# A hybrid attention block on eight cores: x tiles in pieces, key weights loaded between own blocks, roundings moved

## The chip, the cores and the metric

One Trainium2 chip, eight cores, one launch of the same program on each. The metric is device time in microseconds (us) of the slowest core. Each core has TensorE (PE, matrix products), VectorE (DVE), ScalarE (ACT), GpSimd (POOL) and SyncE (SP), which here issues all DMA transfers; they run side by side, each in its own program order, and wait for one another through semaphores.

## The reference

Sequence 2048, model width 1024, head width 64, chunks of 64, one layer, all float32:

```
h = rms_norm(x, norm_mix_pre);  P = h @ w_in -> qa, ka, va, qd, kd, vd;  rotary on qa, ka, qd, kd
A = sliding-window attention (8 query heads, 2 key heads, window 128, a sink per head)
B = differential attention (4 heads): (softmax1 - lam * softmax2) @ vd, rms_norm per head, chunk-causal
x = x + rms_norm(concat(A, B) @ w_out, norm_mix_post)
h = rms_norm(x, norm_ffn_pre)
x = x + rms_norm((silu(h @ w_gate) * (h @ w_up)) @ w_down, norm_ffn_post)
```

## The kernel before, in words

Each core owns two tiles of 128 query rows (tile c and tile 15 - c) and computes keys and values of all 16 tiles itself, so no core waits for another. Matrix products are taken at full precision as three passes: an operand is rounded to a high part (`hi`, ACT), the rest is its low part (`lo`, DVE, sometimes POOL), and PE computes hi*hi, lo*hi and hi*lo (`product`, L1401 to L1403). So nothing is multiplied before ACT and then DVE have handled it.

Stages, in the order of PE's program (from L1640 on): `warm_up` (20 transposes of a constant, L1409); `own(u)` for u = 0 to 15, the own two tiles times the weights w_dq (u below 8) and w_qa, one chunk of 128 of the contraction per unit, six matmuls of 128x512; `own_kva(0)` and `(1)`, the same for the banded keys and values; `project`, keys (w_kd) and values (w_vd) of 16 tiles, with the banded attention between; after the first tile `own_kva(2)`, which needs the *halo*, the x tile ahead of the own one; then eight attention items k = 0 to 7 (`turn_a` transposes probabilities, `attend` multiplies by values, `score` makes scores of item k + 2, `o_turn` transposes a normed output), with the output projection `out_project` beginning in the last two; then the gated MLP and the last norm.

What sets the order: every engine runs a list written out by hand, and SP's list is one queue. SP loads the first block, four x loads of 128x512 (`load_own_x`, two own tiles s = 0 and 1, two halves), the own units 0 to 23 through a ring of 12 buffers (`load_own(u)` waits until PE is done with unit u - 12), then all sixteen weight loads `load_kvw` (L481), then the halo (L463). ACT rounds in the same order: own units (L688), x (L681), key and value weights (`hi_kvw`, L696), copies of q (`hi_q`, L710 and L711), the halo (L673). POOL rounds the last four weights (L591) and subtracts for the halo (L597). In attention ACT copies transposed probabilities (`copy_a`, tile `at`, L785), takes exponents (L777), rounds w_out's first four units (`hi_tail`, `early_hi`, L803) and the normed outputs (`o_hi`, L796); DVE takes maxima, combines the two maps (`combine`) and subtracts (`o_lo`, `lo_tail`).

Of the kernel before, what the change touches and what calls it, by code (L numbers as in the profile page):

```python
# [22 lines left out]
F32 = mybir.dt.float32  # L23
# [43 lines left out]
KV_BY_POOL = 12  # L67
# [12 lines left out]
WARM_UP = 20  # L80
# [50 lines left out]
def out_units_beside(k, n):  # L131

    if k < ITEMS - 2:
        return []
    if k == ITEMS - 2:
        return [EARLY, EARLY + 1] if n == 1 else []
    first = EARLY + 2 + 2 * n
    return [first, first + 1]
# [26 lines left out]
def build_program():  # L165
# [128 lines left out]
    xt_first_loaded, xt_first_hi_done, xt_first_split = sems("xt_first_loaded", 2), sem("xt_first_hi_done"), sem("xt_first_split")  # L294
# [3 lines left out]
    kvw_hi_late = sem("kvw_hi_late")  # L298
# [159 lines left out]
    with nc.Block() as block_:  # L458
        @block_.sync
        def _(sp):  # L460
# [35 lines left out]
            def load_own_x(s, first, loaded):  # L496

                sp.dma_start(xt_raw[:, s, first:first + KC // 2, :],
                             xt_in[s, :, first * P:(first + KC // 2) * P].rearrange("p (c n) -> p c n", c=KC // 2))\
                    .then_inc(loaded[s], 16)  # L500
# [20 lines left out]
            for n in range(KV_UNITS):  # L521
                load_kvw(n)
# [48 lines left out]
        def _(pool):  # L571
# [17 lines left out]
            def hi_kvw(n):  # L589
                pool.wait_ge(kvw_loaded[n], 16)  # L590
                pool.tensor_scalar(wkv_hi[:, n // KC, n % KC, :], wkv_raw[:, n // KC, n % KC, :],  # L591
                                   g_mix_col[:, n % KC:n % KC + 1], 1.0, ALU.mult, ALU.mult).then_inc(kvw_hi_late, 1)

# [48 lines left out]
            for n in range(KV_BY_POOL, KV_UNITS):  # L642
                hi_kvw(n)
# [25 lines left out]
        def _(act):  # L669
# [8 lines left out]
            def hi_own_x(s, first, loaded, done):  # L678

                act.wait_ge(loaded[s], 16)  # L680
                act.activation(xt_hi[:, s, first:first + KC // 2, :], xt_raw[:, s, first:first + KC // 2, :], ACT.Copy)\  # L681
                    .then_inc(done, 1)
# [165 lines left out]
            hi_own_x(0, 0, xt_first_loaded, xt_first_hi_done)  # L848
            hi_own_x(1, 0, xt_first_loaded, xt_first_hi_done)
            hi_own(1)  # L850
            hi_own(2)
            hi_own_x(0, KC // 2, xt_loaded, xt_hi_done)
            hi_own(3)
            hi_own_x(1, KC // 2, xt_loaded, xt_hi_done)
            for u in range(4, OWN_UNITS):
# [52 lines left out]
            for k in range(ITEMS):  # L908
                later = units_of(k + 2) if k + 2 < ITEMS else []
                for n, (group, _) in enumerate(groups_of(k)):  # L910
                    if k == ITEMS - 2 and n == 0:
                        exp_unit(k + 1, *units_of(k + 1)[3])
                    copy_a(group)
                    for u in out_units_beside(k, n):
                        hi_tail(u)
# [13 lines left out]
                    if n == 3 and k in (1, 3):  # L929
                        for u in range(k - 1, k + 1):  # L930
                            hi_tail(u)
                if k >= 1:
# [930 lines left out]
```

## Time and profile before

| | us |
|---|---|
| three timed runs | 529.64, 544.27, 576.74 (median 544.27) |
| the profiled execution | 530.12 |
| its span on the slowest core (core 2) | 528.5 |
| spans of the eight cores | 523.6 to 528.5 |
| PE busy on core 2 | 510.9 (97%) |
| DVE, ACT, POOL busy | 308.5, 268.0, 81.8 |
| chain that ended last | PE 85%, DMA 4%, DVE 3%, issue 2%, ACT 2%, SP's queue 2%, POOL 1% |
| read by DMA | 69.83 MB, mean 135 GB/s |

The span runs from the first to the last instruction of a core; the execution's own time is a little more. A busy share is a mean over stages with different limits; the chain is the work that ended last, followed back to what released each step.

### The profile page before, as it was taken

To read this page: it belongs to the slowest core of one execution; us is meant where nothing else is said; L and a number is where in the kernel's file an instruction comes from. 1 tells how busy PE (TensorE), PEld (TensorE's weight loads), DVE (VectorE), ACT (ScalarE), POOL (GpSimd) and SP (SyncE) were. 2 spreads that over 40 slices of the span, in tenths; PEclk is the share of its full clock that TensorE was granted. 3 is DMA by queue.
4 is the path that set the end of the run, shared out by engine and by line. 5 is a ranking of instruction groups with operands and counts; after the bars stand their busy time and mean duration, and the time that the engine had idled before them with its cause. 6 is when DMAs were issued, how large, how long until landed. Compare 5 with 4: busy or idle time off the path is not lost.

```text
span 528.5 us, 8424 instructions; the slowest of 8 cores (523.6 to 528.5 us)
## 1 busy us (share of the span) xinstructions
PE 510.9 (97%) x2515; PEld 416.6 (79%) x2523; DVE 308.5 (58%) x505; ACT 268.0 (51%) x490; POOL 81.8 (15%) x113
## 2 busy tenths in 40 slices
PE   6999899999999999999999999999999999999995
PEld 5886787877878888877777887878888888888884
DVE  3687756743743433357777866756557564467514
ACT  4667536563542222234677675755827447056421
POOL 1023442432321221100021332100000000000001
PEclk8899999999999999999999999999999999999998
DMA  8989425343211111200200195849777676656602
GB/s 219 309 190 308 147 73 184 104 145 124 85 46 47 45 46 45 84 7 1 79 2 2 25 271 199 225 103 308 200 187 187 180 191 186 193 168 184 195 32 80
DMA packets 36469, 71.43 MB, mean 135 GB/s; under 512 B 4037, under 2 KB 7621, under 8 KB 36426
## 3 DMA queue, kind: packets, MB, share of 16 engines
q1 hardware_dynamic: 36426, 70.90, 46.3%
q8 instruction: 22, 0.36, 0.3%
q14 instruction: 21, 0.17, 0.1%
HBM read 69.83 MB, written 1.05 MB: 134 GB/s over the span
## 4 chain that ended last, share of the span: by engine, by line
PE 85%; DMA 4%; DVE 3%; issue 2%; ACT 2%; SPq 2%; POOL 1%; DVEq 0%; POOLq 0%; ACTq 0%
PE ps L1401 24%; PE ps L1403 24%; PE ps L1402 24%; PE ps L1533 3%; PE ps L1558 3%; DMA halo_raw<-xt 2%; SPq L481 2%; PE ps L1446 2%; PE ps L1542 1%; DMA xt_raw<-xt 1%; PE ps L1629 1%; PE ps L1487 1%; PE ps L1509 1%; DVE tops L1132 1%; PE ps L1499 1%
## 5 line engine op out<-in xcount | busy, mean ns | idle before, releaser
L1401 PE MATMUL ps<-wkv_hi,xt_hi 128*128 128x512 f32 x256 | 103.1, 403 | 1.0 <-DVE wkv_lo L1014 0.9
L1403 PE MATMUL ps<-wkv_hi,xt_lo 128*128 128x512 f32 x256 | 100.1, 391 | 0.0
L1402 PE MATMUL ps<-wkv_lo,xt_hi 128*128 128x512 f32 x256 | 99.9, 390 | 0.0
L1187 DVE SCALAR_TENSOR_TENSOR ring_lo<-ring_raw,first_block,ring_hi 128x512 fp32r<-128x512 f32 x96 | 66.5, 748 | 16.1 <-ACT ring_hi L805 15.8
L1401 PE MATMUL ps<-ring_hi,h_hi 128*128 128x512 f32 x176 | 69.0, 392 | 0.0
L1403 PE MATMUL ps<-ring_hi,h_lo 128*128 128x512 f32 x176 | 68.6, 390 | 0.0
L1402 PE MATMUL ps<-ring_lo,h_hi 128*128 128x512 f32 x176 | 68.5, 389 | 0.0
L805 ACT ACTIVATE ring_hi<-ring_raw,first_block 128x512 fp32r<-128x512 f32 x96 | 62.3, 720 | 12.1 <-DMA ring_raw<-w_gu 12.0
L1076 DVE TENSOR_TENSOR keys<-ps,keys 64x512 fp32r<-64x512 f32 x32 | 22.1, 690 | 71.8 <-ACT keys L724 71.6
L1401 PEld LDWEIGHTS ps<-wkv_hi,xt_hi 128*128 128x128 f32 x256 | 48.1, 188 | 14.7 <-issue 5.2
L1403 PEld LDWEIGHTS ps<-wkv_hi,xt_lo 128*128 128x128 f32 x256 | 48.0, 188 | 10.5
L1402 PEld LDWEIGHTS ps<-wkv_lo,xt_hi 128*128 128x128 f32 x256 | 48.2, 188 | 8.8
L603 POOL TENSOR_TENSOR rope_c<-rope_c,rope_s 128x512 f32<-128x512 f32 (+1 forms) x19 | 33.0, 1739 | 110.1 <-DVE rope_s L1046 104.3
L724 ACT ACTIVATE keys<-ps 64x512 fp32r<-64x512 f32 x32 | 18.9, 591 | 39.2 <-PE ps L1446 39.0
L1401 PEld LDWEIGHTS ps<-ring_hi,h_hi 128*128 128x128 f32 x176 | 33.0, 188 | 7.2 <-issue 0.4
L1403 PEld LDWEIGHTS ps<-ring_hi,h_lo 128*128 128x128 f32 x176 | 33.0, 188 | 7.0
L1402 PEld LDWEIGHTS ps<-ring_lo,h_hi 128*128 128x128 f32 x176 | 33.1, 188 | 6.6
L1185 DVE TENSOR_TENSOR ring_lo<-ring_raw,ring_hi 128x512 fp32r<-128x512 f32 x48 | 30.5, 689 | 12.6 <-ACT ring_hi L803 12.5
L738 ACT ACTIVATE values<-ps,rstd 128x512 f32<-128x512 f32 x16 | 10.9, 684 | 47.6 <-PE ps L1403 47.6
L1401 PE MATMUL ps<-ring_hi,gt_hi 128*128 128x512 f32 x88 | 34.4, 391 | 0.0
L1403 PE MATMUL ps<-ring_hi,gt_lo 128*128 128x512 f32 x88 | 34.3, 389 | 0.0
L1402 PE MATMUL ps<-ring_lo,gt_hi 128*128 128x512 f32 x88 | 34.2, 389 | 0.0
(168 smaller groups left out, 855.6 us busy)
## 6 DMA issues: line engine op xcount, KB each, us to landing
ring_raw<-w_gu SPq DMA_DIRECT2D x88, 256.0 KB, 3.6
ring_raw<-w_down SPq DMA_DIRECT2D x44, 256.0 KB, 3.7
xn_sb<-xn SPq DMA_DIRECT2D x17, 512.0 KB, 6.4
xt_raw<-xt SPq DMA_DIRECT2D x14, 512.0 KB, 4.0
ring_raw<-w_out SPq DMA_DIRECT2D x12, 256.0 KB, 8.0
own_raw<-w_qa SPq DMA_DIRECT2D x8, 256.0 KB, 9.4
wkv_raw<-w_kd SPq DMA_DIRECT2D x8, 256.0 KB, 5.8
wkv_raw<-w_vd SPq DMA_DIRECT2D x8, 256.0 KB, 10.6
```

The source lines that it names most:

```text
L603: pool.tensor_tensor(rope_c[:, j % 2, 0:width], rope_c[:, j % 2, 0:width], swapped_of(j)[:, 0:width], ALU.add)\
L724: last = act.activation(keys[0:HD, POS[i], e::2, :], src[e * HD:(e + 1) * HD], ACT.Copy)
L738: act.activation(values[:, POS[i], :], ps[:, v_bank(i), :], ACT.Copy, scale=rstd[:, i:i + 1])\
L805: act.activation(hi, raw, ACT.Copy, scale=gain).then_inc(tail_hi_done, 1)
L1076: last = dve.tensor_tensor(keys[HD:P, POS[i], e::2, :], src[e * HD:(e + 1) * HD], keys[0:HD, POS[i], e::2, :].bitcast(F32), ALU.subtract)
L1185: dve.tensor_tensor(lo, raw, hi.bitcast(F32), ALU.subtract).then_inc(tail_split, 1)
L1187: dve.scalar_tensor_tensor(lo, raw, gain, hi.bitcast(F32), ALU.mult, ALU.subtract).then_inc(tail_split, 1)
L1401: pe.matmul(to, a_hi, b_hi, start=first, stop=False)
L1402: pe.matmul(to, a_hi, b_lo, start=False, stop=False)
L1403: return pe.matmul(to, a_lo, b_hi, start=False, stop=last)
L1533: last = pe.matmul(ps[:, b + n, :].rearrange("p (a n) -> p a n", n=P), qs[:, s, a, 2 * head + m, :], keys[:, pos:pos + 4, 2 * head + m, :] ...
L1558: last = pe.matmul(ps[:, O_BANK, 0:VD], at[:, group % 3, a, :], values[:, tile + a, head * VD:(head + 1) * VD], start=(tile + a == 0), sto ...
```

## The change

1. The own x tiles come in four pieces of two chunks (128x256) per tile, eight loads, each pair ahead of the own units that need it; ACT and DVE handle the same pieces, and PE waits for a piece at units 0, 2, 4 and 6. The warm-up has 28 transposes, and PE does eight more after `own(0)` and four after `own(1)`.
2. SP issues the first four key weight loads after own units 14 to 17, the other twelve after own unit 23. ACT rounds all sixteen, POOL none; the halo's rounding comes before the second pair of q copies.
3. At the end of the projections PE takes the last key chunks before the second score and the last tile's turn after two (not four) value chunks; ACT and DVE take the last keys earlier.
4. In attention the four early roundings stand one at a time at the end of items 0, 1, 3 and 5; DVE takes `o_lo` and `o_read` before the last combine in items 2, 4 and 6; in item 7 PE takes each output chunk before the attend, and `o_turn(5)` follows the first of these instead of ending item 6.

The diff, cut to its core:

```diff
-WARM_UP = 20
+WARM_UP = 28
+FILL = (8, 4)
...
-    first = EARLY + 2 + 2 * n
-    return [first, first + 1]
+    return ([6, 7], [8, 9, 10], [11, 12, 13], [14, 15])[n]
...
             sp.dma_start(first_block[:, :], first_in).then_inc(own_loaded[0], 16)
-            load_own_x(0, 0, xt_first_loaded)
-            load_own_x(1, 0, xt_first_loaded)
+            load_own_x(0)
             load_own(1)
-            load_own(2)
-            load_own_x(0, KC // 2, xt_loaded)
-            load_own(3)
-            load_own_x(1, KC // 2, xt_loaded)
-            for u in range(4, KC):
-                load_own(u)
+            for piece in range(1, 4):
+                load_own_x(piece)
+                load_own(2 * piece)
+                load_own(2 * piece + 1)
...
-            for n in range(KV_UNITS):
+                if 0 <= u - KV_BESIDE < KV_EARLY:
+                    load_kvw(u - KV_BESIDE)
+            for n in range(KV_EARLY, KV_UNITS):
                 load_kvw(n)
             load_xt(HALO)
...
-            for n in range(KV_BY_POOL, KV_UNITS):
-                hi_kvw(n)
             lo_halo()
...
-            for n in range(KC):
+            for n in range(KC + KC // 2):
                 hi_kvw(n)
             hi_q(0)
-            for n in range(KC, KV_BY_POOL):
+            for n in range(KC + KC // 2, KV_UNITS):
                 hi_kvw(n)
+            hi_x(HALO)
             hi_q(1)
-            hi_x(HALO)
...
+            hi_k(TILES - 1)
             exp_unit(0, *first[0])
-            hi_k(TILES - 1)
+            copy_v(TILES - 2)
             exp_unit(0, *first[1])
-            copy_v(TILES - 2)
...
+                    if k == ITEMS - 1 and n == 0:
+                        o_hi(k - 2)
+                    if n == 3 and k < ITEMS - 1:
+                        hi_tail((k + 1) // 2)
...
-                    if n == 3 and k in (1, 3):
-                        for u in range(k - 1, k + 1):
-                            hi_tail(u)
-                if k >= 1:
+                if k == 0:
+                    hi_tail(0)
+                if k >= 1 and k != ITEMS - 2:
                     o_hi(k - 1)
...
             rope_sum_last()
+            top_of(0, *first[0])
+            lo_k(TILES - 1)
             top_of(0, *first[1])
-            lo_k(TILES - 1)
...
+                    if k == ITEMS - 2:
+                        for u in out_units_beside(k, 1):
+                            lo_tail(u)
+                        o_read_of(k)
+                        for u in out_units_beside(k + 1, 0):
+                            lo_tail(u)
+                    if k >= 2:
+                        o_lo(k - 1)
+                    if 2 <= k < ITEMS - 2:
+                        o_read_of(k)
+                    combine(k + 1, 2)
...
                 own(u)
+                if u < len(FILL):
+                    warm_up(FILL[u])
...
+            project(end, 0, KC // 2, KC)
             score(0, *first[1])
-            project(end, 0, KC // 2, KC)
-            project(last, 1, 0, KC // 2)
+            project(last, 1, 0, 2)
             turn(job_of(end))
-            project(last, 1, KC // 2, KC)
+            project(last, 1, 2, KC)
...
                     turn_a(k, group, tile)
+                    if k == ITEMS - 1:
+                        out_project(0, 2 + n, 3 + n)
                     if n >= 1:
                         attend(k, *groups[n - 1])
...
+                    if k == ITEMS - 1 and n == 0:
+                        pe.wait_ge(o_read, k)
+                        o_turn(k - 2)
                 attend(k, *groups[-1])
-                if k >= 1:
+                if k >= 1 and k != ITEMS - 2:
                     o_turn(k - 1)
```

SP's list around the key weights, before (`w_qa` and `w_kva` are own units, `w_kd` and `w_vd` the key and value weights, `halo_raw` the halo):

```order
L478 DMA own_raw<-w_qa 128x512 x2
L520 DMA rope_q_sb<-rope_q 128x2x128
L478 DMA own_raw<-w_kva 128x256 x8
L481 DMA wkv_raw<-w_kd 128x512 x8
L481 DMA wkv_raw<-w_vd 128x512 x8
L463 DMA halo_raw<-xt 128x1024
```

and in the change:

```order
L478 DMA own_raw<-w_qa 128x512
L481 DMA wkv_raw<-w_kd 128x512
L478 DMA own_raw<-w_qa 128x512
L518 DMA rope_q_sb<-rope_q 128x2x128
L481 DMA wkv_raw<-w_kd 128x512
L478 DMA own_raw<-w_kva 128x256
L481 DMA wkv_raw<-w_kd 128x512
L478 DMA own_raw<-w_kva 128x256
L481 DMA wkv_raw<-w_kd 128x512
L478 DMA own_raw<-w_kva 128x256 x6
L481 DMA wkv_raw<-w_kd 128x512 x4
L481 DMA wkv_raw<-w_vd 128x512 x8
```

Four of the `w_kd` loads have moved between own units; twelve weight loads still stand right ahead of the halo, which follows these rows.

ACT's list from the last own units to the halo, before (`wkv_hi` are rounded weights, `qs` copies of q, `junk` squares for a norm):

```order
L688 ACTIVATE own_hi<-own_raw,first_block 128x256 x8
L696 ACTIVATE wkv_hi<-wkv_raw,first_block 128x512 x8
L710 ACTIVATE qs<-ps 64x4x128
L711 ACTIVATE qs<-ps 64x4x128
L710 ACTIVATE qs<-ps 64x4x128
L711 ACTIVATE qs<-ps 64x4x128
L696 ACTIVATE wkv_hi<-wkv_raw,first_block 128x512 x4
L710 ACTIVATE qs<-ps 64x4x128
L711 ACTIVATE qs<-ps 64x4x128
L710 ACTIVATE qs<-ps 64x4x128
L711 ACTIVATE qs<-ps 64x4x128
L673 ACTIVATE halo_hi<-halo_raw 128x1024
```

and in the change:

```order
L681 ACTIVATE own_hi<-own_raw,first_block 128x256 x8
L689 ACTIVATE wkv_hi<-wkv_raw,first_block 128x512 x12
L703 ACTIVATE qs<-ps 64x4x128
L704 ACTIVATE qs<-ps 64x4x128
L703 ACTIVATE qs<-ps 64x4x128
L704 ACTIVATE qs<-ps 64x4x128
L689 ACTIVATE wkv_hi<-wkv_raw,first_block 128x512 x4
L666 ACTIVATE halo_hi<-halo_raw 128x1024
L703 ACTIVATE qs<-ps 64x4x128
L704 ACTIVATE qs<-ps 64x4x128
L703 ACTIVATE qs<-ps 64x4x128
L704 ACTIVATE qs<-ps 64x4x128
```

The four weights that POOL had stand on ACT ahead of the halo, and four copies of `qs` have gone behind it.

PE's list from item 6 into item 7, before (`probs` are turned, `values` attended, `ring` is w_out with `mix`, and `o_norm` is the turned output of item 5):

```order
L1542 MATMUL ps<-ident,probs_a_102 128x128 x4
L1558 MATMUL ps<-values,at 128x128 x8
L1567 MATMUL ps<-ident,o_norm 128x128
L1542 MATMUL ps<-ident,probs_b_100 128x128 x4
L1401 MATMUL ps<-ring_hi,mix_hi 128x512
L1402 MATMUL ps<-ring_lo,mix_hi 128x512
L1403 MATMUL ps<-ring_hi,mix_lo 128x512
L1401 MATMUL ps<-ring_hi,mix_hi 128x512
L1402 MATMUL ps<-ring_lo,mix_hi 128x512
L1403 MATMUL ps<-ring_hi,mix_lo 128x512
L1542 MATMUL ps<-ident,probs_b_100 128x128 x4
```

and in the change:

```order
L1543 MATMUL ps<-ident,probs_a_102 128x128 x4
L1559 MATMUL ps<-values,at 128x128 x8
L1543 MATMUL ps<-ident,probs_b_100 128x128 x4
L1402 MATMUL ps<-ring_hi,mix_hi 128x512
L1403 MATMUL ps<-ring_lo,mix_hi 128x512
L1404 MATMUL ps<-ring_hi,mix_lo 128x512
L1402 MATMUL ps<-ring_hi,mix_hi 128x512
L1403 MATMUL ps<-ring_lo,mix_hi 128x512
L1404 MATMUL ps<-ring_hi,mix_lo 128x512
L1568 MATMUL ps<-ident,o_norm 128x128
L1543 MATMUL ps<-ident,probs_b_100 128x128 x4
```

The transpose of `o_norm` has gone behind six matmuls of the output projection and item 7's first turn.

## Rows read from the trace of the kernel before

**Rows 1.** Span and mean granted TensorE clock of two cores

```profile
core 1: 523.6 us, clock 0.999
core 2: 528.5 us, clock 0.990
```

**Rows 2.** TensorE's waits on core 2: releaser, us in total, times, longest

```profile
PE ps L1401 <- DVE xt_lo L998: 3.3, 2, 2.2
...
PE ps L1401 <- POOL halo_lo L597: 1.5, 1, 1.5
PE ps L1567 <- POOL o_norm L612: 1.3, 2, 0.8
PE ps L1542 <- ACT at L785: 1.3, 3, 0.7
PE ps L1401 <- DVE wkv_lo L1014: 0.9, 4, 0.4
...
PE ps L1533 <- DVE keys L1076: 0.3, 1, 0.3
PE ps L1446 <- DVE rope_c L1053: 0.2, 1, 0.2
```

**Rows 3.** Stretches of core 2: length, busy us per engine (instructions), clock, DMA share, GB/s

```profile
10.31:15.76 5.45, 5.45 (x13) 4.22 (x14) 4.27 (x7) 4.39 (x8) 0.00 (x0) 0.50 1.00 347
20.00:30.00 10.00, 10.00 (x45) 8.27 (x45) 5.89 (x10) 6.92 (x14) 1.57 (x5) 1.00 0.79 221
40.00:50.00 10.00, 9.54 (x44) 7.08 (x42) 6.83 (x9) 9.11 (x15) 2.33 (x3) 1.00 0.97 312
60.00:230.00 170.00, 169.90 (x831) 136.33 (x831) 84.60 (x159) 66.83 (x128) 42.33 (x48) 1.00 0.27 88
```

**Rows 4.** Chain of work on core 2, 0 to 60 us: start, length, what

```profile
1.98 6.68 DMA xt_raw<-xt
...
29.28 0.43 SPq L481
...
39.27 12.33 DMA halo_raw<-xt
...
55.58 0.35 PE ps L1401
```

**Rows 5.** Timeline of TensorE on core 2: start, length, instruction, idle time before

```profile
1.95 4.17 PE L1409 MATMUL ps<-ident 128*128 128x128 f32 x20 [1.95 <-POOL half L633]
...
36.62 0.28 PE L1401 MATMUL ps<-own_hi,xt_hi 128*128 128x256 f32 x1
...
289.04 0.63 PE L1542 MATMUL ps<-ident,probs_a 128*128 128x128 f32 x4 [0.72 <-ACT at L785]
...
309.90 0.30 PE L1567 MATMUL ps<-ident,o_norm 128*128 128x128 f32 x1 [0.83 <-POOL o_norm L612]
```

**Rows 6.** Timeline of ScalarE (ACT) on core 2

```profile
5.55 0.63 ACT L681 ACTIVATE xt_hi<-xt_raw 128x512 fp32r<-128x512 f32 x1 [0.28 <-DMA xt_raw<-xt]
8.73 0.63 ACT L681 ACTIVATE xt_hi<-xt_raw 128x512 fp32r<-128x512 f32 x1 [2.55 <-DMA xt_raw<-xt]
...
44.99 2.72 ACT L696 ACTIVATE wkv_hi<-wkv_raw,first_block 128x512 fp32r<-128x512 f32 x4 [0.80 <-DMA wkv_raw<-w_vd]
...
287.10 1.14 ACT L803 ACTIVATE early_hi<-early_raw 128x512 fp32r<-128x512 f32 x2
...
288.30 0.60 ACT L785 ACTIVATE at<-ps 128x512 f32<-128x512 f32 x1
```

**Rows 7.** Timeline of VectorE (DVE) on core 2

```profile
31.13 4.28 DVE L1005 SCALAR_TENSOR_TENSOR own_lo<-own_raw,first_block,own_hi 128x256 fp32r<-128x256 f32 x8
```

**Rows 8.** Timeline of GpSimd (POOL) on core 2

```profile
47.67 4.07 POOL L591 TENSOR_SCALAR wkv_hi<-wkv_raw,first_block 128x512 fp32r<-128x512 f32 x4 [14.91 <-DMA wkv_raw<-w_vd]
```

**Rows 9.** Instructions of tile halo_hi on core 1: durations, first and last start

```profile
L1401 PE MATMUL ps<-own_hi,halo_hi x8: 281/283/357, 50.5 to 53.1; 128*128 128x256 f32 x8
...
L673 ACT ACTIVATE halo_hi<-halo_raw x1: 1063/1063/1063, 46.4 to 46.4; 128x1024 fp32r<-128x1024 f32 x1
```

More of the change, by code:

```diff
@@ L676, in hi_x, with hi_own_x @@
                 act.activation(xt_hi[:, t % 2], xt_raw[:, t % 2], ACT.Copy).then_inc(xt_hi_done, 1)
[L678 to L682, printed above, removed]
+            def hi_own_x(piece):
+                for s in range(2):
+                    act.wait_ge(xt_early_loaded[2 * piece + s] if piece < 3 else xt_loaded[s], 16)
+                    act.activation(xt_hi[:, s, 2 * piece:2 * piece + 2, :], xt_raw[:, s, 2 * piece:2 * piece + 2, :], ACT.Copy)\
+                        .then_inc(xt_early_hi_done if piece < 3 else xt_hi_done, 1)
             def hi_own(u):
@@ L847, in _ @@
             hi_own(0)
-            hi_own_x(0, 0, xt_first_loaded, xt_first_hi_done)
-            hi_own_x(1, 0, xt_first_loaded, xt_first_hi_done)
+            hi_own_x(0)
             hi_own(1)
[L851 to L855, printed above, removed]
+            for piece in range(1, 4):
+                hi_own_x(piece)
+                hi_own(2 * piece)
+                hi_own(2 * piece + 1)
+            for u in range(KC, OWN_UNITS):
                 hi_own(u)
@@ L993, in lo_x, with lo_own_x @@
                 dve.tensor_tensor(lo, xt_raw[:, t % 2], hi.bitcast(F32), ALU.subtract).then_inc(xt_split, 1)
-            def lo_own_x(s, first, hi_done, done):
-                dve.wait_ge(hi_done, s + 1)
-                dve.tensor_tensor(xt_lo[:, s, first:first + KC // 2, :], xt_raw[:, s, first:first + KC // 2, :],
-                                  xt_hi[:, s, first:first + KC // 2, :].bitcast(F32), ALU.subtract).then_inc(done, 1)
+            def lo_own_x(piece):
+                for s in range(2):
+                    if piece < 3:
+                        dve.wait_ge(xt_early_hi_done, 2 * piece + s + 1)
+                    else:
+                        dve.wait_ge(xt_hi_done, s + 1)
+                    dve.tensor_tensor(xt_lo[:, s, 2 * piece:2 * piece + 2, :], xt_raw[:, s, 2 * piece:2 * piece + 2, :],
+                                      xt_hi[:, s, 2 * piece:2 * piece + 2, :].bitcast(F32), ALU.subtract)\
+                        .then_inc(xt_early_split if piece < 3 else xt_split, 1)
             def lo_own(u):
@@ L1236, in _ @@
             lo_own(0)
[L1237 to L1238 removed]
+            lo_own_x(0)
             lo_own(1)
[L1240 to L1244 removed]
+            for piece in range(1, 4):
+                lo_own_x(piece)
+                lo_own(2 * piece)
+                lo_own(2 * piece + 1)
+            for u in range(KC, 2 * KC):
                 lo_own(u)
@@ L1304, in _ @@
             rope_sum_last()
+            top_of(0, *first[0])
+            lo_k(TILES - 1)
             top_of(0, *first[1])
-            lo_k(TILES - 1)
+            top_of(1, *second[1], last=False)
+            top_of(1, *second[0], last=True)
             dve.wait_ge(lam_step, 5)
@@ L1309, in _ @@
             combine(0, 0)
-            top_of(1, *second[1], last=False)
-            top_of(1, *second[0], last=True)
             combine(0, 1)
@@ L1403, in product, with warm_up @@
                 return pe.matmul(to, a_lo, b_hi, start=False, stop=last)
-            def warm_up():
-                for _ in range(WARM_UP):
+            def warm_up(count=WARM_UP):
+                for _ in range(count):
                     pe.transpose(ps[:, O_BANK, 0:P], ident[:, :], ident[:, :])
```

77 lines of the change are left out of this document (29 added, 48 removed).

## The prediction

> **What bounds the kernel now.** I read the spans of the cores first [rows 1]. The slowest is core 2 with 528.5 us; core 1, with the same program on its own tiles, needs 523.6. So about 5 us hang on something that one core has and another has not. The reader is to keep that in mind, since the time is that of the slowest core. The profiled execution took 530.12 us, 1.6 more than its span. The median of the three runs shown is 544.27, the fastest 529.64; the profiled execution lies beside the fastest, so the sum below is made against 530.12, and a changed kernel should be compared with a run near that.
>
> Next I read what TensorE (PE) waited for [rows 2]. From 60 to 230 us it was busy 169.90 of 170.00 us, and nothing in the change touches those matmuls [rows 3]. What can be won is in the waits and in the clock: 3.3 us for x's low part (xt_lo), 1.5 for the halo's low part, 0.9 for key and value weights (wkv_lo), and in attention 1.3 for `o_norm`, 1.3 for `at`, 0.3 for keys and 0.2 for `rope_c`. The windows add what a list of waits hides: between 10.31 and 15.76 us the granted clock was 0.50, the lower of the two levels (1.2 of 2.4 GHz), directly after a wait of 2.2 us. Thirteen matmuls took 5.45 us there; at the pace of 20 to 30 us (10.00 / 45 = 0.22) they take 2.9, so 2.5 us went [rows 3].
>
> The chain of work says what is behind the two early waits [rows 4]. The second half of the first x pair was in transfer for 6.68 us. Later, SP issues sixteen weight loads one behind the other from 29.28, the halo's load is issued at 39.27, lands 12.33 us later, and PE starts on it at 55.58.
>
> **The start.** Before own(0) can finish, the first block (272 KB) and two x loads of 256 KB must land, 784 KB; ACT rounds the second x load at 8.73, having waited 2.55 us for it, and PE resumes at 10.31, so 1.6 us after landing [rows 3, 6]. With pieces of 128 KB it takes 528 KB, and that much had landed when ACT started at 5.55 on the first x load of before. So both halves of own(0) follow the warm-up without the 2.2 us wait. The warm-up itself took 4.17 us for 20 transposes from 1.95, 0.21 each [rows 5]; eight more cost 0.9 (at twice the pace) to 1.7, ending at 7.0 to 7.8; the first unit's x is ready near 7 anyway (5.55 + 0.63 for the rounding [rows 6], and about as long for the subtraction). Then own(0), six matmuls of 0.22, ends at about 8.5, and eight fill transposes cover 0.9 to 1.7 us more. The unit own(1) is now complete at 784 KB, landed by 8.73; its rounding and subtraction take about the 1.6 us above, so it starts at 10.4. From there data keep ahead: two units and an x piece are 768 KB, 2.2 us at the 347 GB/s of that stretch, against 2.7 us of matmuls. own(1) to own(3) are 18 matmuls of 0.22 plus four fills and a wait near 0.2 for own(2): own(4) starts at about 14.8. Before, eight matmuls remained after 15.76, so own(4) started at about 17.5. The difference is 2.7; I take **2.5 us**, since the fills may run into data that are ready. Bounds: 0, if the clock falls all the same, and 5.0, if the 2.2 us, the 2.5 us and a little more of the xt_lo waits all go. The four additional DMA issues cost 0.43 us each on SP [rows 4], 1.7 in all; SP is ahead of the data there (the DMA share is 1.00 at 347 GB/s), so I count them as hidden behind the transfers; uncovered they cost 1.7.
>
> The row says of small pieces only that 256 KB moved at 347 GB/s among others. The Trainium skill, "DMA: Bandwidth & Descriptors", section "Bandwidth", advises batches of 1 MiB or more and gives 0.95 us for 64 KB and 6.15 us for 1 MB; read between these, an estimate, two pieces of 128 KB cost 0.6 us more than one of 256 KB, four times that 2.4, and the start would win nearly nothing. The trace of before shows no such piece.
>
> **Key weights and the halo.** In 20 to 30 us the DMA share is 0.79 at 221 GB/s, and in 40 to 50 it is 0.97 at 312 [rows 3]: there is a hole ahead of the crowd. Four of the sixteen loads go into it. SP then issues twelve instead of sixteen loads before the halo: 4/16 of the 9.99 us from 29.28 to 39.27 is 2.5, and the whole string hangs on PE's pace (a ring of twelve own buffers), so it starts 2.5 earlier too. The landing comes earlier by 3.4 (1 MB less to move at 312 GB/s) to 5.9 (with the start's 2.5); I take 4.5, nearer the first, since eight cores load at once there. It lands at 51.6 - 4.5 = 47.1. From landing to the halo's first matmul, core 1 shows 46.4 to 50.5, 4.1 us [rows 9]; so data are ready at 51.2. PE would arrive at 55.58 - 1.5 (its halo wait) - 0.9 (the wkv_lo waits, gone with earlier weights) - 2.5 = 50.7. So it starts there at 51.2 instead of 55.58: 4.4 earlier, of which 2.5 are the start's and **1.9** this part's. Bounds: 2.4 if landing is no longer the limit, and -1.0 if the landing does not move and the halo wait grows by 2.5 while only part of the wkv waits go.
>
> POOL gives up four roundings that took 4.07 us there [rows 8], and ACT takes them, 2.72 us by its own row of four [rows 6]. They stand ahead of halo_hi on ACT, together with the copies of q; their weights land 1.7 us or more before the halo does, and ACT needs less for four (2.72) than their megabyte takes (3.4), so the cover is the transfer of the halo. If the halo landed with them, 0.7 to 2.7 us would be uncovered. The second pair of q copies goes behind halo_hi, where PE does not wait for it.
>
> **End of the projections.** PE now projects the second four chunks of the last key tile before the score that waited 0.3 us for the keys' low part; twelve matmuls of 0.22 cover it, and with the pipe's refilling that is **0.5 us**. The turn of the last tile, which waited 0.2 for `rope_c`, has the score and two V chunks ahead of it since that projection, where it had four chunks: about as much (a score is four to six matmuls). DVE now ends the rotation ahead of a maximum, so I leave the 0.2 as it is. Bounds: 0, if the wait only moves to the next score, and 0.9.
>
> **Attention.** At the ends of items 1 and 3 two early roundings (1.14 us) stand on ACT right ahead of `at`, for which PE waits: `at` starts at 288.30 where PE's transposes follow at 289.04 after 0.72 us of idling [rows 5, 6]. Each now goes alone behind a copy of `at`. Two of the three waits (1.3 in all, the longest 0.7) hang on this: **1.0 us**; bounds 0.5 and 1.3. At the end of item 6, `o_turn` waited 0.83 for POOL's o_norm at 309.90 [rows 5]; it now stands behind the next output chunk, six matmuls of about 0.22 (1.3 us), which covers it. The chunks now stand ahead of the attend of their group and need their low parts on DVE earlier; for that I take 0.2 of new waiting. **0.6 us**; bounds 0 and 0.8. DVE's other order in items 2 and 4 (o_lo and o_read before the last combine) is free while o_hi is done in time; each miss costs about the 0.3 of the smallest waits. Net here: 1.0 + 0.6.
>
> **Sum.** 2.5 + 1.9 + 0.5 + 1.0 + 0.6 = 6.5; 530.1 - 6.5 = **523.6 us**.
>
> **Rivals.**
> *No limit at the halo.* The transfer moves by the full 5.9 and PE runs through: the early part wins 2.5 + 2.4 = 4.9, and with the upper bounds behind it (0.9 + 1.3 + 0.8 = 3.0) the time is 522.2; with 0.7 more of the xt_lo waits gone, 521.5. For it: the DMA hole. Against it: eight cores fill it at once.
> *The start gives nothing.* Smaller pieces bring the data no faster: four more issues uncovered (1.7) and fills that run into ready data (0.8) take the 2.5 back, or the clock falls in the shorter wait; the rest stays, 526.1. For it: until 10.31 the wait is for transfers, and the bytes of x and the first units are the same. Against it: 347 GB/s with SP ahead, and core 1, whose 523.6 is what an early part without such losses gives. The rule on batches quoted above is on this rival's side.
> *Slower.* Four weight loads stand in the one queue ahead of w_kva. At 221 to 312 GB/s, 1 MB makes these 3.4 to 4.7 us late. DVE ends their low parts at 35.41 (31.13 + 4.28) and PE takes the last of them at 36.62 [rows 5, 7], so 1.2 us are to spare. Late by 4.7, PE waits 3.5 and, as after the 2.2 us wait, works at half clock for a loss of 2.5, 6.0 against the start's 2.5; the halo part stays at zero. That is 530.1 + 3.5 - 2.1 = 531.5. It turns slower from a lateness of about 3.3 on, with the clock's fall. Against it: the early loads sit among units that PE's pace spaces out, and the hole is in front of these.
> *Order on DVE or ACT in attention.* Waits of 0.3 at six items take back 1.8: 525.4.
>
> **How the numbers follow.** Chances: the forecast 0.47 (own range 522.3 to 525.3), no limit at the halo 0.17, the start gives nothing 0.19, attention gives back 0.10, slower 0.07. 523.6 is the likeliest. The range to hold 8 in 10 reaches from 520.8 (the early part at 6.3 and 3.0 behind it, near the upper bounds) to 526.8 (the start nothing, 1.9 at the halo, 1.4 of the 2.1 behind it). A measurement tells about 2% here, 10.6 us: faster by that needs under 519.5, for which every bound must fall at once (0.04); slower by it needs over 540.7, beyond the slow rival (0.02); within 2% 0.94.
>
> **What would show it.** Right: core 2's granted clock is 1.00 from 7 to 20 us, own(4) starts near 15; no 2 us wait for xt_lo, only short ones for own_lo; halo_hi starts near 47 and the halo's matmuls near 51 on the slowest core, and the spans of the cores lie within 3 us; the waits for `at`, keys and o_norm in attention add up to about 1 us. Wrong: a half clock in the first 20 us, a wait for wkv_lo or own_lo over 1 us, or new waits between 250 and 330 us.

## The result, and the profile after

| | before | after |
|---|---|---|
| median of eight runs each | 538.25 us (529.64 to 576.74) | 535.46 us (526.01 to 585.45) |
| ratio, after to before | | 0.9914, 95% interval 0.9895 to 0.9934 |
| the profiled execution | 530.12 | 526.01 |
| spans of the cores | 523.6 to 528.5 | 523.1 to 524.6 |

The medians hold executions in which one die ran at a lower clock, after as before; the ratio and the profiles leave these out. The change makes the kernel 0.86% faster, 4.1 us by the two profiled executions, where 6.5 us (523.6) were forecast.

PE's waits on core 2 after the change (releaser, us in total, times, longest), to be read beside [rows 2]:

```profile
PE ps L1534 <- ACT probs_b L770: 3.1, 3, 1.4
...
PE ps L1402 <- DVE own_lo L1006: 1.6, 4, 0.8
PE ps L1543 <- ACT at L778: 0.2, 1, 0.2
PE ps L1447 <- DVE rope_c L1051: 0.2, 1, 0.2
```
On this core the waits for xt_lo, wkv_lo, the halo, keys and `o_norm` are gone and one of three for `at` is left. Two new ones stand there: 1.6 us for own_lo, and 3.1 us for probs_b, which was 0.4 before. The chain that ended last, by engine, from the page of the profile:

```profile
PE 92%; DVE 3%; issue 2%; DMA 1%; ACT 1%; DVEq 0%; SPq 0%; POOLq 0%; ACTq 0%; POOL 0%
```
PE has 92% of it instead of 85%, DMA 1% instead of 4%.

The windows of core 2 (columns as in [rows 3]) show the hole ahead of the weights filled (0.79 at 221 GB/s before), and the stretch behind it relieved:

```profile
20.00:30.00 10.00, 10.00 (x46) 8.29 (x45) 5.62 (x10) 5.48 (x9) 1.93 (x5) 1.00 1.02 323
...
40.00:50.00 10.00, 10.00 (x46) 8.27 (x45) 8.22 (x14) 9.88 (x17) 1.79 (x1) 1.00 0.76 246
```
ACT on core 2 shows what the x pieces and the weights brought:

```profile
5.59 0.42 ACT L674 ACTIVATE xt_hi<-xt_raw 128x256 fp32r<-128x256 f32 x1 [0.38 <-DMA xt_raw<-xt]
7.82 0.72 ACT L681 ACTIVATE own_hi<-own_raw,first_block 128x512 fp32r<-128x512 f32 x1 [1.81 <-DMA own_raw<-w_dq]
...
46.97 1.04 ACT L666 ACTIVATE halo_hi<-halo_raw 128x1024 fp32r<-128x1024 f32 x1
```
The second x piece is rounded at 5.59, where the second load was at 8.73 [rows 6]; the same 528 KB had landed at 5.55 before. own(1), 784 KB, is there at 7.82. Core 2 is among the early ones here: over the eight cores ACT begins on the second piece at 5.59 to 9.59, 7.41 in the median, where the first x load of before was taken up at 5.74 in the median. On core 2 the halo is rounded at 46.97 without any wait for its transfer, and PE meets it at 50.88 instead of 55.58 [rows 4]. What PE met on the way:

```profile
31.39 0.36 PE L1402 MATMUL ps<-own_hi,xt_hi 128*128 128x256 f32 x1 [0.37 <-DVE own_lo L1006]
...
32.81 0.36 PE L1402 MATMUL ps<-own_hi,xt_hi 128*128 128x256 f32 x1 [0.82 <-DVE own_lo L1006]
...
50.88 0.36 PE L1402 MATMUL ps<-own_hi,halo_hi 128*128 128x256 f32 x1
```
There is a wait at the first unit of own_kva and one at the second, 1.2 us together. That is where much of the earlier start went, as the experiments show. Core 5, the slowest after the change, still had the wait at the second x piece and the lower clock after it: the granted clock was 0.50 from 11.00 to 14.40 us (0.63 a matmul, at 14.40 again 0.40).

```profile
10.68 0.52 PE L1402 MATMUL ps<-own_hi,xt_hi 128*128 128x512 f32 x1 [2.06 <-DVE xt_lo L998]
11.00 0.63 PE L1403 MATMUL ps<-own_lo,xt_hi 128*128 128x512 f32 x1
...
14.40 0.40 PE L1404 MATMUL ps<-own_hi,xt_lo 128*128 128x512 f32 x1
```
From the starts of matmuls in each trace I made this table: median over the eight cores, and the latest core or longest time in brackets. "own_kva" is its first matmul, "weights" the first product with wkv, "halo end" the last matmul on the halo, "rest" the time from there to the last matmul.

| kernel | own_kva | own_kva to weights | weights to halo end | halo end | rest |
|---|---|---|---|---|---|
| before | 33.45 (34.10) | 6.62 (7.29) | 16.86 (18.00) | 57.18 (58.41) | 463.80 |
| after | 32.22 (34.84) | 7.95 (8.91) | 13.96 (14.02) | 54.18 (55.12) | 462.79 |
| e1 | 32.42 (32.90) | 8.13 (9.25) | 13.91 (14.38) | 54.44 (55.61) | 461.20 |
| e2 | 32.53 (33.25) | 8.06 (9.34) | 14.03 (14.62) | 54.77 (56.25) | 461.77 |
| e3 | 31.91 (32.98) | 7.31 (7.98) | 16.68 (18.12) | 55.78 (58.40) | 462.00 |
| e4 | 32.11 (35.44) | 7.25 (8.18) | 13.82 (14.51) | 53.19 (55.77) | 463.76 |
| e5 | 31.91 (35.69) | 8.50 (9.35) | 13.97 (13.99) | 54.17 (55.97) | 462.79 |
| e6 | 32.33 (33.06) | 7.98 (7.98) | 13.66 (15.06) | 54.16 (56.10) | 462.75 |
| e7 | 32.32 (33.21) | 8.30 (9.42) | 13.97 (14.37) | 54.67 (55.86) | 462.78 |
| e8 | 32.75 (33.47) | 7.97 (9.25) | 13.66 (14.17) | 54.39 (56.87) | 460.73 |
| e9 | 31.92 (32.76) | 8.55 (9.24) | 14.19 (14.89) | 54.58 (55.81) | 462.75 |
| e10 | 32.13 (32.64) | 8.05 (9.38) | 14.04 (14.82) | 54.01 (55.62) | 462.76 |
| e11 | 31.46 (33.20) | 8.43 (9.86) | 14.20 (14.99) | 54.44 (55.90) | 460.73 |
| e12 | 32.64 (36.43) | 6.55 (7.94) | 14.91 (15.85) | 54.62 (58.17) | 460.75 |

The rest is alike on the cores of an execution within 0.2 us, but for single cores of some kernels up to 0.7, so differences of 0.3 between medians count there. The columns ahead of it vary from core to core and between executions by a microsecond and more, and each line is one execution.

The 1.0 us won in the rest (463.80 to 462.79) has three parts, again from medians: the scores' beginning to the first turned probabilities 26.07 to 25.67, items 0 to 5 **49.96 to 51.20**, items 6 and 7 with the output projection 33.46 to 31.60. The middle one went the wrong way.

### The profile page after: what moved, and what is told of

Same layout as the page of the kernel before. It is cut to its first block, busy times and chain, and to the rows that moved or that the text cites. A ratio compares the mean times of both kernels' runs of the same rounds, so it can differ in the third digit from the quotient of the medians.

```text
span 524.6 us, 8497 instructions; the slowest of 8 cores (523.1 to 524.6 us)
## 1 busy us (share of the span) xinstructions
PE 510.5 (97%) x2543; PEld 419.7 (80%) x2543; DVE 308.1 (59%) x509; ACT 271.0 (52%) x498; POOL 77.3 (15%) x109
## 4 chain that ended last, share of the span: by engine, by line
PE 92%; DVE 3%; issue 2%; DMA 1%; ACT 1%; DVEq 0%; SPq 0%; POOLq 0%; ACTq 0%; POOL 0%
PE ps L1402 26%; PE ps L1404 26%; PE ps L1403 26%; PE ps L1559 3%; PE ps L1534 3%; PE ps L1447 2%; DMA xt_raw<-xt 1%; PE ps L1543 1%; PE ps L1532 1%; PE ps L1630 1%; DVE tops L1130 1%; DVE probs_b L1159 1%; PE ps L1488 1%; PE ps L1510 1%; PE ps L1500 1%
```

## The experiments

**Attention: who makes PE wait for probs_b.** PE's score waits there for an exponent, this for a maximum on DVE. DVE and POOL in the changed kernel, core 5, two pieces of `combine` and the subtraction that POOL does for w_out (early_lo):

```profile
270.25 0.78 DVE L1159 SCALAR_TENSOR_TENSOR probs_b<-probs_b,factor 128x512 f32<-128x512 f32 x1
270.96 1.76 DVE L1159 SCALAR_TENSOR_TENSOR probs_b<-probs_b,factor 128x512 f32<-128x512 f32 x1
```
```profile
270.46 1.71 POOL L613 TENSOR_TENSOR early_lo<-early_raw,early_hi 128x512 fp32r<-128x512 f32 x1
```
```profile
279.53 0.38 PE L1532 MATMUL ps<-mask_keys_sb,mask_rows_sb 128*128 128x512 bf16 x1 [1.31 <-ACT probs_b L770]
```
and in the kernel before, core 2:

```profile
274.08 0.75 DVE L1161 SCALAR_TENSOR_TENSOR probs_b<-probs_b,factor 128x512 f32<-128x512 f32 x1
274.74 0.86 DVE L1161 SCALAR_TENSOR_TENSOR probs_b<-probs_b,factor 128x512 f32<-128x512 f32 x1
```
```profile
275.04 1.71 POOL L618 TENSOR_TENSOR early_lo<-early_raw,early_hi 128x512 fp32r<-128x512 f32 x1
```
The second piece takes 1.76 instead of 0.86 us. POOL began 0.21 us after the first piece, and the second ended only 0.55 us after POOL had ended; before, POOL began 0.96 after the first and came in behind the second. Everything later on DVE, the maxima too, is 0.9 us later, and so is PE. The theory: the two block each other. The rival: DVE's new order in items 2 and 4.

e1 puts POOL's subtraction ahead of the norm:

```diff
             for k in range(ITEMS):
+                if k == 0:
+                    lo_early(0)
+                elif k in (1, 3, 5):
+                    lo_early((k + 1) // 2)
                 o_scale(k)
-                if 1 <= k <= EARLY:
-                    lo_early(k - 1)
```

> The changed kernel with one edit: POOL's four subtractions for w_out's first units (early_lo) stand ahead of an item's norm instead of behind it. Theory A (POOL's subtraction holds up DVE's combine, which took 2.46 and 2.53 us for two pieces where it took 1.53 before): each of the two pairs falls back to about 1.5, TensorE's waits for probs_b at the ends of items 3 and 5 fall from 1.3 to 1.4 us to about 0.4 each, and the stretch from the halo's end to the last matmul is about 2.0 us shorter than 462.8. Theory B (the waits come from DVE taking o_lo and o_read ahead of the last combine): nothing changes, waits stay 3.0 in all.

Measured, core 5:

```profile
271.08 1.48 DVE L1161 SCALAR_TENSOR_TENSOR probs_b<-probs_b,factor 128x512 f32<-128x512 f32 x2
```
```profile
266.47 1.28 POOL L613 TENSOR_TENSOR early_lo<-early_raw,early_hi 128x512 fp32r<-128x512 f32 x1 [5.27 <-ACT early_hi L798]
```
```profile
PE ps L1534 <- ACT probs_b L772: 1.1, 3, 0.4
```
The pieces take 1.48, POOL alone 1.28 instead of 1.71, and the waits fall from 3.0 to 1.1. The rest is 461.20, 1.6 less (2.0 expected; 0.4 went to item 1, where the first subtraction now meets a combine, which took 1.71 instead of 1.28). The ratio to before is 0.9887 (95% interval 0.9863 to 0.9911).

e2 puts DVE's order back:

```diff
-                    if k >= 2:
+                    if k == ITEMS - 2:
                         o_lo(k - 1)
-                    if 2 <= k < ITEMS - 2:
-                        o_read_of(k)
                     combine(k + 1, 2)
+                    if 2 <= k < ITEMS - 2:
+                        o_lo(k - 1)
+                        o_read_of(k)
```

> The changed kernel with DVE's order of items 2 and 4 as it was: the last combine first, then o_lo and o_read. Theory A (POOL's subtraction beside the combine): waits for probs_b stay near 3.0 us, since the maxima that decide them come behind all three in either order. Theory B (DVE's order): the two waits of 1.3 to 1.4 fall to those of before, about 0.2 each, and the stretch behind the halo is 2.4 us shorter.

Neither theory's numbers came. The waits for probs_b fell to 1.1, but the rest only by 1.0, to 461.77 (one profile; e2 was timed too seldom for a ratio). Core 5:

```profile
270.89 2.48 DVE L1159 SCALAR_TENSOR_TENSOR probs_b<-probs_b,factor 128x512 f32<-128x512 f32 x2
...
288.18 1.53 DVE L1159 SCALAR_TENSOR_TENSOR probs_b<-probs_b,factor 128x512 f32<-128x512 f32 x2
```
```profile
271.12 1.71 POOL L613 TENSOR_TENSOR early_lo<-early_raw,early_hi 128x512 fp32r<-128x512 f32 x1
...
289.14 1.71 POOL L613 TENSOR_TENSOR early_lo<-early_raw,early_hi 128x512 fp32r<-128x512 f32 x1
```
```profile
276.41 0.79 PE L1560 MATMUL ps<-values,at 128*128 128x128 f32 x5 [0.71 <-DVE o_row L1166]
```
In item 2 POOL still falls on the pair (2.48), and PE now also waits 0.71 us for o_row, which the late order delays. This shifts PE, and in item 4 POOL comes 0.96 after the pair's start and the pair takes 1.53. So DVE's order isn't what costs: e1 keeps the new one and is faster. But it moves a race, in which POOL comes 0.2 to 0.3 us after the pair's start (the pair takes 2.5) or 0.96 after it (1.5). In e3, with the attention code of the changed kernel unaltered, item 2 fell on the good side and item 4 on the bad one (waits for probs_b 2.1, rest 462.00). Which part of the change moved POOL onto the pair in item 2 stays open: it falls there with either order of DVE.

**The start and the weights, each without the other.** e3 is the changed kernel without its second part:

```diff
-                if 0 <= u - KV_BESIDE < KV_EARLY:
-                    load_kvw(u - KV_BESIDE)
-            for n in range(KV_EARLY, KV_UNITS):
+            for n in range(KV_UNITS):
                 load_kvw(n)
...
+            for n in range(KV_BY_POOL, KV_UNITS):
+                hi_kvw(n)
             lo_halo()
```

with ACT's and DVE's lists of before for these units.

> The changed kernel without its second part: all sixteen key and value weights load after own unit 23, POOL rounds the last four, the halo's rounding stands behind both pairs of q copies. Theory A (early weights push w_kva back, and the halo no longer waits): the waits of own_kva(0) for own_lo, 1.0 to 1.7 us on seven cores, vanish, and the waits for wkv_lo and the halo come back, 2 to 4 us; the halo ends at 55 to 57 on the slower cores, 1 to 2 us later than in the changed kernel. Theory B (the start alone did it): the halo ends as early as in the changed kernel, near 54 to 55.

The ratio is 0.9937 (0.9912 to 0.9962). The halo ends at 58.40 on the slowest core, as before (58.41); in the median it ends at 55.78, 1.4 earlier. Theory A came in half: the waits for wkv_lo are back on all cores but core 1, but those for own_lo didn't vanish. Core 7:

```profile
PE ps L1412 <- DVE own_lo L1013: 2.4, 3, 1.1
PE ps L1412 <- DVE wkv_lo L1022: 2.2, 3, 1.8
```
e4 is the kernel before with the second part alone, the same lines the other way round.

> The kernel before with the second part of the change alone (four weight loads between own units, all roundings on ACT, halo's rounding ahead of the second q copies). Theory A: from own_kva's first matmul to the halo's end no core needs over 23 us (24.3 on core 2 before), with short waits for own_lo at most, since this start reaches w_kva later; the halo ends near 55.5 on the slowest core, span near 526. Theory B (weights matter little, the start is what counts): spans as before, 527 to 528.5.

The ratio is 0.9924 (0.9889 to 0.9959). From the weights' first product to the halo's end it takes 13.82 instead of 16.86, and the slowest core ends the halo at 55.77 (theory A: near 55.5), 2.6 earlier, though it had a wait and the lower clock in its start:

```profile
PE ps L1393 <- DVE own_lo L1000: 2.3, 1, 2.3
```
By the slowest core the weights alone are worth 2.6 us at the halo's end, the start alone nothing, and both together 3.3. By the median of the cores it is 4.0, 1.4 and 3.0, and the ratios, less what the rest gained, say the same (about 4.0, 1.5 and 3.5, each uncertain by 1 to 2 us). So the weights carry the gain. The start may win something alone, but beside the early weights no run shows a gain by it: all eight kernels here with the new x pieces and four early weights end the halo at 54.01 to 54.77 in the median, e4 with the old start at 53.19.

**Why the start's gain is gone by the first weight product.** own_kva to weights took 6.62 before and takes 7.95. e5 leaves the fill out, e6 loads two weights early instead of four, e7 puts the fill between the two halves of own(0).

```diff
-WARM_UP = 28
-FILL = (8, 4)
+WARM_UP = 20
+FILL = ()
```

> The changed kernel with the warm-up of before (20 transposes) and no fill. Theory A (the fill keeps TensorE's clock up while the first x pieces and units come): on several cores matmuls of 128x512 in the first 20 us go at 0.43 us instead of 0.22, own_kva(0) starts 1 to 2.5 us later there (33.5 to 35 instead of 31.4 to 32.9), and the slowest core ends 1 to 2 us later. Theory B (the smaller pieces bring the data early enough by themselves): starts of own_kva(0) as in the changed kernel, the time the same or 0.5 us shorter.

The ratio is 0.9903 (0.9869 to 0.9937), not to be told from the changed kernel's. Theory A's slower end didn't come. Core 7 shows what the fill is meant to guard against, the lower clock after a wait (0.50 from 19.1 to 22.2 us):

```profile
17.64 0.47 PE L1402 MATMUL ps<-own_hi,xt_hi 128*128 128x512 f32 x1 [2.89 <-DVE own_lo L1006]
...
19.55 0.63 PE L1403 MATMUL ps<-own_lo,xt_hi 128*128 128x512 f32 x1
```
It reached own_kva at 35.69, and by the halo's end it was no later (55.97) than the slowest cores of the other kernels with early weights (55.12 to 56.87, e12 aside), since it had no waits in own_kva: 6.62. That the fill helps is not shown: core 5 of the changed kernel fell to the lower clock with it.

```diff
-KV_EARLY = KC // 2
+KV_EARLY = 2
```

> The changed kernel with two instead of four weight loads ahead of own units of w_kva. Theory A (early weights push w_kva back in a full queue, 0.8 us for each 256 KB): the waits for own_lo in own_kva fall from 1.0 to 3.1 us to about 0.5, its first weight product starts 6.6 to 7.5 us after own_kva's first matmul instead of 7.9 to 9.3, and the halo is waited for by 0.5 to 1.5 us, so the halo's end moves by -0.5 to 0. Theory B (w_kva is late because of the total of bytes, not of the order): waits for own_lo as in the changed kernel.

Theory A missed: own_kva to weights is 7.96 to 7.98 on seven cores and 7.55 on the eighth, so the early weights aren't the limit by themselves. The ratio is 0.9901 (0.9862 to 0.994). PE, DVE and POOL on core 1:

```profile
32.06 0.36 PE L1402 MATMUL ps<-own_hi,xt_hi 128*128 128x256 f32 x1 [0.44 <-DVE own_lo L1006]
...
33.48 0.36 PE L1402 MATMUL ps<-own_hi,xt_hi 128*128 128x256 f32 x1 [0.83 <-DVE own_lo L1006]
```
```profile
31.05 0.48 DVE L1044 SCALAR_TENSOR_TENSOR rope_s_own<-ps,rstd,rope_q_sb 128x256 f32<-128x256 f32 x1
31.44 0.48 DVE L1006 SCALAR_TENSOR_TENSOR own_lo<-own_raw,first_block,own_hi 128x256 fp32r<-128x256 f32 x1
31.83 1.50 DVE L1006 SCALAR_TENSOR_TENSOR own_lo<-own_raw,first_block,own_hi 128x256 fp32r<-128x256 f32 x1
```
```profile
30.23 1.29 POOL L598 TENSOR_TENSOR rope_c<-rope_c,rope_s 128x512 f32<-128x512 f32 x1 [0.57 <-DVE rope_s L1044]
31.67 1.38 POOL L598 TENSOR_TENSOR rope_c<-rope_c,rope_s_own 128x512 f32<-128x512 f32 x1 [0.15 <-DVE rope_s_own L1044]
```
DVE does rotation parts until 31.4 and only then w_kva's low parts, and the second of these takes 1.50 instead of 0.48, while POOL's sum runs. That is the block of e1 again. It was there in the kernel before too (one low part of 1.51 or 1.52 on every core, inside the 4.28 for eight in [rows 7]), covered on the six cores that came to own_kva after 33 us and took 6.6 to the weights. Cores 1 and 7, which came at 31.03 and 31.43, took 7.28 and 7.12 already then.

```diff
                 for s in range(2):
+                    if u == 0 and s == 1:
+                        warm_up(FILL[0])
...
-                if u < len(FILL):
+                if 1 <= u < len(FILL):
                     warm_up(FILL[u])
```

> The changed kernel with the eight fill transposes between the two halves of own(0) instead of behind it. Theory A (a core that waits 2 us for the second x tile loses the clock, as core 5 did): no core shows 0.43 us a matmul before 20 us, waits for xt_lo fall from 2.1 to 1.2 at most, and the slowest core is 0.5 to 1.0 us earlier at own_kva(0). Theory B (it is the data, not the clock): own_kva(0) starts as in the changed kernel, 31.4 to 34.8 by core.

No core fell to the lower clock, and the latest own_kva is 33.21 instead of 34.84 (in the median 32.32, as before the edit); but the slowest halo's end is 55.86 and the ratio 0.991 (0.9879 to 0.9941), the same. What the latest core won didn't reach the halo.

e9 and e10 take away DVE's order and POOL's sum one by one.

```diff
             rope_parts(0)
-            rope_parts(1)
             for u in range(2 * KC, OWN_UNITS):
                 lo_own(u)
+            rope_parts(1)
...
             own_kva(0)
             turn(0)
-            turn(1)
             own_kva(1)
+            turn(1)
```

> The changed kernel with DVE's second set of rotation parts behind the low parts of w_kva instead of ahead of them, and the turn that needs it behind own_kva(1). Theory A (own_kva waits because DVE first does two sets of rotation parts, 1.4 us each, and POOL's sum then blocks the second low part): the time from own_kva's first matmul to the first weight product falls from 7.9 to 9.3 to between 6.6 and 7.3, the waits for own_lo in own_kva by about 1. Theory B (w_kva itself lands too late): that time stays at 7.9 and over, and only moves from one wait to the next.

```diff
+            pool.wait_ge(own_split, OWN_UNITS)
             rope_sum(0)
             rope_sum(1)
...
             own_kva(0)
+            own_kva(1)
             turn(0)
             turn(1)
-            own_kva(1)
```

> The changed kernel with POOL's two rotation sums waiting for the last low part of w_kva, and both turns behind own_kva(1). DVE's order is unchanged. Theory A (POOL's sum of 1.3 us holds up DVE's subtraction, which has two inputs in SBUF as well): the wait of 0.8 us (0.98 of pace lost) at own_kva's second unit is gone on all cores, the one of 0.4 at the first unit stays, 1.0 us less from own_kva's start to the first weight product. Theory B (w_kva lands late): the wait at the second unit stays.

Low parts (own_lo) on DVE, core 1, in e6 and then in e10 (durations in ns, least, median, longest):

```profile
L1006 DVE SCALAR_TENSOR_TENSOR own_lo<-own_raw,first_block,own_hi x23: 471/745/1500, 8.0 to 35.2; 128x512 fp32r<-128x512 f32 x15, 128x256 fp32r<-128x256 f32 x8
```
```profile
L1007 DVE SCALAR_TENSOR_TENSOR own_lo<-own_raw,first_block,own_hi x23: 472/746/752, 9.8 to 35.4; 128x512 fp32r<-128x512 f32 x15, 128x256 fp32r<-128x256 f32 x8
```
The long one is gone in e10, 752 at most. Yet own_kva to weights stays at 8.55 in e9 and 8.05 in e10, and the ratios are 0.9945 (0.9919 to 0.9972) and 0.9928 (0.9901 to 0.9955): the waits moved to later units, where ACT waits for w_kva's transfer. Theory B was right about the time, A about the block. That left the case of two limits at the same height, which e12 tests: e9's and e10's edits (both turns behind own_kva(1)), two early weights, and POOL's early subtractions ahead of the norms.

> The kernel of e11 with two instead of four weight loads ahead of own units of w_kva. Theory A (two limits stand at the same height in own_kva: DVE and POOL, which e9 and e10 relieve, and the landing of w_kva behind the early weights, which e6 relieves; each alone is replaced by the other): own_kva to the first weight product falls from 8.0 to 8.4 (median of cores in e6, e10, e11) to 6.6 to 7.2; part of it is then waited for at the halo, 0.5 to 1.5 us; the halo's end at 52.5 to 55.0, span 521, the execution 522.5 to 524. Theory B (the transfers ahead of own_kva are late whatever stands in the queue before them): it stays at 7.9 or more, the execution at 524.5 to 525.5.

own_kva to weights is 6.55 in the median. Three of the six cores with 6.5 to 6.8 came late to own_kva (33.49 to 36.43), where lateness alone gives that; the other three (cores 0, 1 and 5, at 31.43 to 32.42) show that the waits are gone, while cores 6 and 7 still take 7.9. So there were two limits, and relieving one left the other; with both relieved, most cores are free of them. But the next stands right behind; core 5:

```profile
PE ps L1405 <- POOL halo_lo L592: 1.6, 1, 1.6
PE ps L1405 <- DVE own_lo L1009: 1.1, 1, 1.1
```
The halo is waited for, 0.4 to 1.6 us on most cores, its end is at 54.62 in the median, and two cores fell to the lower clock in the start (own_kva at 34.76 and 36.43). The profiled execution, 526.93, missed the 522.5 to 524 that were expected. The ratio is 0.9874 (0.985 to 0.9899).

**Put together.** e8 is the changed kernel with e6's and e7's edits, and POOL's subtractions at the ends of items 1, 3 and 5, the first two together:

```diff
             for k in range(ITEMS):
+                if k in (1, 3, 5):
+                    lo_early((k + 1) // 2)
+                if k == 1:
+                    lo_early(0)
                 o_scale(k)
```

> The changed kernel with two early weight loads, the fill inside own(0), and POOL's early subtractions at the ends of items 1, 3 and 5 ahead of the norms (the first two together at the end of item 1). From the parts: 1.8 us less behind the halo (461.0 from its end to the last matmul), 0.5 to 1.0 less ahead of it on the slowest core: span about 522, the execution 523.5, a ratio to the kernel before near 0.985. If the early loads or the fill give nothing, about 524.5 and 0.987.

The rest is 460.73, 2.06 less than in the changed kernel, and the ratio 0.9861 (0.9826 to 0.9895). e11 has the same subtractions, e9's and e10's edits and four early weights.

> The changed kernel with e9's and e10's edits together (sums behind the last low part, second rotation parts behind it, both turns behind own_kva(1)) and POOL's early subtractions ahead of the norms. If the waits of own_kva are DVE's order and POOL's sums, own_kva to the first weight product takes 6.6 to 7.0 on all cores; behind the halo 460.7 to 461.1; the halo's end is at 53 to 54.5 on the slowest core, where the halo may be waited for by up to 1 us; span 521, the execution 522.5 to 524, ratio to the kernel before 0.983 to 0.986. If the kva waits were late transfers, as e8: 0.986.

Its rest is 460.73 too, its ratio 0.9894 (0.9874 to 0.9914), own_kva to weights 8.43 instead of the 6.6 to 7.0 expected: e12 differs by two early weights instead of four, so here their transfers were the limit. Of e8, e11 and e12 none is clear of the others. What they share, POOL's subtractions away from the combines, is 2.0 us of the rest. It shows in the times too: the five times behind e8's ratio (523.74 to 525.59) lie below all of e5, e6 and e7 on the same chip (from 525.87), which lack it, and e11's (524.46 to 525.31) below all of e9 and e10 (from 525.71). Their early parts end the halo in the median where the changed kernel does. e4's early part with POOL's subtractions moved was not run.

## Why the prediction was right and wrong

The sign, the stages and most waits came as forecast. The size didn't: 4.1 us of 6.5, and 526.01 lies near the upper end of the range, not at 523.6. Step by step:

- **The start, 2.5 us: the step that failed first.** Its own mechanism held on core 2, from whose rows it was worked out: 528 KB were there at 5.59 and own(1) at 7.82, the granted clock was 1.00 from 7 to 20 us, own(4) started at 14.43 (14.8 forecast) and own_kva 2.7 us earlier. In the median over the cores own(4) came 1.35 and own_kva 1.2 earlier, and core 5 had the half clock that was named as a sign of being wrong. But e4, with the old start, began own_kva at 32.11 in its profile, so of these 1.2 not much can be told from the spread between executions. And the step took for granted that what is won at own(4) is won at the first weight product. It isn't: DVE's rotation parts, POOL's sum and w_kva's transfer stood there, covered by PE's lateness. At the weights core 2 is 1.0 earlier; the changed kernel's median is 40.20, the old one's 40.06. So the term was worth about 0 over the cores, its lower bound. The "slower" rival had named this place, with 1.2 us to spare on core 2; 2.5 us of gain less these 1.2 leave 1.3 to be waited, and own_kva to weights grew by 1.33 in the median. The two numbers should have been set against each other.
- **Weights and halo, 1.9: too small.** From the weights to the halo's end 2.9 us were won in the median, and 3.3 with the whole early part on the slowest core (58.41 to 55.12, against 4.4 forecast). The halo was rounded at 46.97 on core 2, as the forecast of "near 47" said. The waits for wkv_lo, which were 2.0 to 2.8 us on cores 0, 3 and 4, were counted with core 2's 0.9 only. On core 2 itself PE meets the halo 4.7 earlier, close to the 4.4; that is luck, since it is 1.0 and 3.7 and not 2.5 and 1.9. And the time is that of the slowest core, which is now core 5.
- **The small pieces.** The prediction counted on 528 KB in pieces as early as in one load (5.55). That held on cores 2 and 3 (5.59 and 5.64); the other six began on the second piece at 6.51 to 9.59, and the median is 7.41 against 5.74. In the other kernels with pieces the medians are 5.89 to 7.06, in e4 with the old loads 5.92. So the pieces came no earlier and mostly later, by an amount that these runs can't tell from the spread. From the Trainium skill, "DMA: Bandwidth & Descriptors", section "Bandwidth", the prediction had estimated 0.6 us more for such a pair; the page's figures are for transfers issued from GpSimd, and here SP issues them.
- **End of the projections, 0.5:** 0.4 measured.
- **`at`, 1.0, and DVE's order, 0: the other step that failed.** Two of the three waits for `at` went, as forecast. Items 0 to 5 took 1.24 longer all the same. The prediction put the new order at nothing because it asked only for o_hi's slack, and not what POOL does beside `combine`; POOL's subtraction on the pair cost about 0.9 us at each of two items. The new waits between 250 and 330 us were among its signs of being wrong. With POOL out of the way the items take 49.61 (e1) and 49.18 (e8), a gain of 0.35 and 0.78 of the 1.0; 1.1 us in three waits for probs_b are left there, where it was 0.4 before.
- **Item 6's `o_turn`, 0.6:** 1.86 with items 6 and 7 whole; both waits for `o_norm` (1.3) went, not only the one that I priced, and the new wait for low parts that I had subtracted didn't come. What the other 0.5 us are is not shown.

The rival "order on DVE or ACT in attention" described what happened in kind, though not its cause: it took 1.8 back, and here items 0 to 5 lost 1.24 where 1.0 was to be won.

## What to carry to other kernels

An early stage's gain counts only up to the next place where engines meet: before adding it to the sum, ask of each later meeting point how long its inputs had been ready, and take no more than the least of these. Cores that already arrive early show it in the trace before: two of them took 7.1 to 7.3 us where the others took 6.6. Two engines that seem independent in a profile may block each other for the length of an instruction, so look for one operation whose duration doubles now and then, and at what the other engine does at that moment. And when one wait is taken away and the time stays, expect a second limit at the same height; take both away at once in an experiment.

## What the runs showed of the hardware that I had not expected

A DVE operation with two inputs in SBUF and a POOL operation beside it did not share: the second piece of a combine took 1.76 us, where one alone takes 0.75, beside a POOL subtraction that alone takes 1.28, and a low part of w_kva took 1.50 instead of 0.48 beside a POOL sum of 1.3. They ended 0.55 and 0.28 us after POOL had ended. It went the other way as well: POOL's subtraction shows 1.71 where it came in behind a running piece, and 1.28 in e1 with DVE elsewhere. A maximum read from PSUM (1.21) ran beside POOL's subtraction (1.26) at its usual length, on core 5 of the changed kernel at 276.56. The Trainium skill, "SBUF — State Buffer", section "Who interferes with whom", says that a DVE instruction with two SBUF inputs contends with a GpSimd instruction that reads SBUF, that the shared pair of ports is an exclusive lock, and that the order of issue decides who blocks. The trace agrees: each time the one that came second took longer (1.76 and 1.50 on DVE, 1.71 on POOL).
